# Latent attention: the memory's eight chunks prepared in every second step instead of in eight steps in a row

### What is the reference?

```python
def rms_norm_2(x, g):
    return x * lax.rsqrt(jnp.mean(x * x, axis=-1, keepdims=True) + EPS) * g

for l in range(DEPTH):                       # DEPTH = 2
    ...
    y_d = mla(ud, cos, sin, ...)             # 4 heads, 512 queries, 512 keys
    cat = jnp.concatenate([y_a, y_b, y_c, y_d], axis=-1)
    x = x + rms_norm_2(cat, g_branch[l]) @ w_out[l]
    hq = rms_norm_2(x, g_xq[l])
    mn = rms_norm_2(mem, g_mem[l])           # 256 x 1024
    q, kv = hq @ x_wq[l], mn @ x_wkv[l]
    ...
```

### Which lines change?

ScalarE squares chunk c in step 2c + 2 instead of c + 2. VectorE scales chunk c, adds its square and forms its low part in step 2c + 2 instead of c + 3. The work itself, its buffers and its semaphores stay.

```diff
@@ def side_act(act, step):
-            if 2 <= step < 2 + KC:
-                memory.square(act, step - 2)
+            if step >= 2 and step % 2 == 0 and step < 2 + 2 * KC:
+                memory.square(act, step // 2 - 1)
             if step in (10, 12, 14):
                 weights.split_high(act, base + step // 2 - 4)
@@ def side_dve(dve, step, place):
-            if place == "scores" and step == 3:
+            if place == "scores" and step == 2:
                 dve.wait_ge(sem("load_mem"), 16)
-            if place == "scores" and 3 <= step < 3 + KC:
-                memory.high_dve(dve, step - 3)
+            if place == "scores" and step >= 2 and step % 2 == 0:
+                memory.high_dve(dve, step // 2 - 1)
                 if step >= 4:
-                    memory.add(dve, step - 3)
-            if place == "end" and 3 <= step < 3 + KC:
-                memory.low(dve, step - 3)
+                    memory.add(dve, step // 2 - 1)
+            if place == "end" and step >= 2 and step % 2 == 0:
+                memory.low(dve, step // 2 - 1)
```

### What did one profiled run look like?

One profiled execution on the slowest core, in us unless ns is written; L12 is line 12 of the kernel. 1 busy time (PEld: TensorE's weight loads), 2 busy tenths in 40 slices (PEclk: granted clock), 3 DMA queues, 4 the chain that ended last, 5 costly groups with the idle time before them and its releaser, 6 DMA issues. The chain is left out here.

```text
span 3215.2 us, 38320 instructions
## 1 busy us (share of the span) xinstructions
PE 3066.1 (95%) x14320; PEld 2394.0 (74%) x14320; DVE 1623.4 (50%) x2468; ACT 1327.0 (41%) x2194; POOL 1581.0 (49%) x862
## 2 busy tenths in 40 slices
PE   8989999999998999999999988899999988989999
PEld 6766788888766678888887756688888764768887
DVE  3863357732467434775348764433324955543321
ACT  4445433333443554333343475532323257442221
POOL 5634655554764455555565443344444534344443
PEclk9999999999999999999999989999999998999999
DMA  4211233333221123333323102233333211223333
GB/s 135 67 59 47 79 101 96 98 106 105 92 69 60 52 67 99 98 99 108 105 87 97 48 20 66 60 98 99 98 104 100 67 34 33 72 73 98 99 99 105
DMA packets 73736, 265.07 MB, mean 82 GB/s; under 512 B 8656, under 2 KB 9168, under 8 KB 73168
## 3 DMA queue, kind: packets, MB, share of 16 engines
q1 hardware_dynamic: 73552, 262.62, 26.6%
HBM read 260.49 MB, written 2.10 MB: 82 GB/s over the span
## 5 line engine op out<-in xcount | busy, mean ns | idle before, releaser
L376 POOL TENSOR_TENSOR low<-raw,high 128x1024 fp32r<-128x1024 f32 x482 | 1179.7, 2449 | 1148.8 <-ACT high L367 1115.5
L391 PE MATMUL bank<-slot_r,low 128*128 128x512 f32 (+1 forms) x3648 | 1423.8, 390 | 0.0
L392 PE MATMUL bank<-slot_r,high 128*128 128x512 f32 (+1 forms) x3648 | 1423.4, 390 | 0.0
L390 PE MATMUL bank<-slot_r,high 128*128 128x512 f32 (+1 forms) x3328 | 1323.8, 398 | 44.2 <-POOL low L376 15.0
L367 ACT ACTIVATE high<-raw 128x1024 fp32r<-128x1024 f32 x482 | 507.5, 1055 | 900.4 <-PE bank L392 826.7
L392 PEld LDWEIGHTS bank<-slot_r,high 128*128 128x128 f32 x3648 | 688.6, 189 | 147.2
L391 PEld LDWEIGHTS bank<-slot_r,low 128*128 128x128 f32 x3648 | 689.7, 189 | 144.5 <-issue 5.8
L390 PEld LDWEIGHTS bank<-slot_r,high 128*128 128x128 f32 x3328 | 629.0, 189 | 214.8 <-issue 50.3
L1624 DVE SCALAR_TENSOR_TENSOR tmp<-padded,small,tmp 128x512 f32<-128x512 f32 x176 | 209.7, 1249 | 0.0
L880 POOL TENSOR_SCALAR tmp<-tmp,stat 128x512 f32<-128x512 f32 (+3 forms) x128 | 79.9, 625 | 144.9 <-DVE stat L854 119.7
L2111 DVE SCALAR_TENSOR_TENSOR slots<-padded,small,slots 128x512 f32<-128x512 f32 x128 | 132.9, 1096 | 0.0
(11 more groups left out here) (316 smaller groups left out, 3134.4 us busy)
## 6 DMA issues: line engine op xcount, KB each, us to landing
raw<-w SPq DMA_DIRECT2D x482, 512.0 KB, 3.5
slots<-x_in SPq DMA_DIRECT2D x4, 512.0 KB, 6.5
slots<-mem_in SPq DMA_DIRECT2D x2, 1024.0 KB, 4.7
out<-slots SPq DMA_DIRECT2D x8, 256.0 KB, 4.6
const<-const_in SPq DMA_DIRECT2D x1, 1095.5 KB, 10.2
padded<-p_in SPq DMA_DIRECT2D x2, 512.0 KB, 5.1
tmp<-masks_in SPq DMA_DIRECT2D x1, 512.0 KB, 11.0
small<-small SPq DMA_DIRECT2D x2, 231.5 KB, 2.9
```

Of the source, the lines that this page charges most:

```text
L376: pool.tensor_tensor(self.low[:, t % PARTS, :], self.raw[:, t % RING, :], self.high[:, t % PARTS, :].bitcast(F32), ALU.subtract).then_inc( ...
L390: pe.matmul(acc, lhs[0], rhs[1], start=first, stop=False)
L391: pe.matmul(acc, lhs[1], rhs[0], start=False, stop=False)
L392: return pe.matmul(acc, lhs[0], rhs[0], start=False, stop=last)
```

### How fast was the old version?

| | |
|---|---|
| median of 3 runs | 3219.67 us (3214.8 to 3219.79) |
| the profiled execution's own time | 3216.99 us |
| its span | 3215.2 us |
| busy share: TensorE, VectorE, ScalarE, GpSimd | 95%, 50%, 41%, 49% |
| mean granted TensorE clock | 0.984 |
| a latent attention, first maximum to last PV matmul (layer 0 of the block) | 1904.37 to 1950.62 us |

### Did it help?

The edit cost 0.65% of the run time.

The changed kernel took 3237.17 us (median of 4, 3232.93 to 3238.55), the kernel before 3217.61 us in the same comparison. The medians differ by 19.6 us, 0.61%; the comparison's own ratio is 1.0065, 95% interval 1.0053 to 1.0076, so slower, clear of the noise. The profiled execution took 3236.58 us, its span is 3234.8 us, and the instructions are the same 38320.

A forecast was written before the change was run, and what follows sets the result against it. VectorE was taken to set the pace in steps 3 to 10. Losses of 2.6, 1.2, 1.2 and 0.7 make 5.7 us per layer, about 11 for both, 10.8 after hiding: 3230.5 us, range 3223 to 3237, slower 0.80.

The forecast's parts named there:

- The loop over two steps: Latent attention, steps 3 to 10: two steps take 4.67 us instead of 3.80, about 2.6 us lost by step 10.
- The pause: Step 12, PT copy waiting for PV: square, sum and next maximum queue behind; copy to exp 3.13 us, 1.2 more.
- Step 14: Latent attention, behind the PV wait: the queueing of step 12 repeats, an estimated 1.2 us more per layer.
- Step 16: End of the latent attention: the last reciprocal waits for the eighth square, an estimated 0.7 us more per layer.
- what hides behind waits of TensorE: Both layers: a little of the about 11 us lost is hidden, leaving 10.8.
- The way to the other side: Squares done before VectorE needs them: steps 3 to 10 average 1.46 us, not 1.90; 3.5 saved per layer; 3212.7; faster 0.07.

### Why was the prediction wrong: the loop was right, the step behind the pause was too small?

The forecast was 3230.5 us (3223 to 3237), slower; the changed kernel took 3237.17. The forecast put a cost of 10.8 us on top of 3219.67; measured were 19.6 us between the medians, and 20.2 by the last PV of the two layers. Direction and the loop as its cause held, the size did not: of the 9.4 us that the stage lost beyond the forecast, step 14 holds 5.8 and the steps up to 11 hold 1.9.

**The main cause.** VectorE works its program off in order. The sum of a chunk was put in the step in which ScalarE squares that chunk, and the square stands last in ScalarE's step, behind the exponential and the PT copy. VectorE therefore stops at the sum, and the reciprocal, the next maximum and, through them, the next exponential stop behind it. With the sums alone taken one chunk later the kernel took 3210.45 us, less than the 3216.76 before; with the squares alone put into the step of the sum, and nothing spread, it took 3241.13. So the same-step wait makes the whole loss, about 26.7 us beside the spread without it, and the spread by itself saves about 6. The Trainium skill, "TensorE: Matmul & The Clock Gate", section "Architectural detail: the array is 16× 32×32, not 1× 128×128", states that ScalarE and VectorE take their queues strictly first in, first out; the rows agree: a maximum whose scores were ready stood behind a sum that waited 1.81 us.

**The loop over two steps: right in its period, its total by luck.** Forecast were 4.67 us for two steps, which had taken 3.80, and three such pairs with about 2.6 us lost by step 10. The maxima of steps 7, 9 and 11 stand 4.71 us apart (1918.51, 1923.22, 1927.93). Step 11 came 2.62 us late in one layer and 4.45 in the other, but not as three losses of 0.9. From step 7 to 9 the loss was 0.90 and 0.91 us, as forecast. From 5 to 7 it was 0.57 and 0.56, since a normalization in each step had made that pair last 5.1 us before. From 9 to 11 it was 0.06 and 0.07, since that pair had lasted 4.65 us: VectorE's scaling in step 10 took 1.18 us there instead of 0.34. Steps 0 to 5 made up the rest, 1.09 and 2.91. The pace of 1.90 us per step held in the kernel before only from step 7 to 10, and the forecast took one layer's rows for both: the kernel before reached step 11 after 22.53 us in one layer and 21.09 in the other.

**The pause: right.** At the PV pause the forecast let square, sum and the next maximum queue behind the late PT copy: 3.13 us from that copy to exponential 13. Measured were 3.17, so 1.25 more than before.

**Step 14: the term that failed.** The forecast took step 14 for a repeat of the pause and put 1.2 us per layer on it, an estimate from the same rows. Exponential 15 follows exponential 14 after 5.67 and 6.94 us instead of 2.19 and 2.20: 3.5 and 4.7 us more. The loop accounts for 1.3 of it; the rest, 2.2 and 3.5 us, is a second chain that the forecast did not follow. The blocked sum also held back the reciprocals that GpSimd needs. GpSimd's next work was the low part of a weight tile, whose end frees the ring slot; that started at 1940.47, behind the pause, instead of in it, so the DMA was issued at 1942.85 and ScalarE, which has to split that tile ahead of the last exponential, waited 3.05 and 4.32 us for it. With only that weight split moved ahead of the pause the DMA wait was gone, exponential 15 followed exponential 14 after 3.46 us, 1.3 more than before and as the loop asks, and the kernel took 3229.15 us, a cost of 12.4 beside 3216.76. That this lies near the forecast 10.8 is in part chance: by the trace of that run 4.0 of the 8.0 us that it saved came through step 14 to the last PV, the rest from a first PV at a higher clock and from outside the two stages.

**Step 16: a little too large.** For the last reciprocal, which now waits for the eighth square, 0.7 us were forecast; from exponential 15 to the last PV it took 0.32 and 0.33 us more than before.

**Not in the sum.** From the maximum of step 11 to the start of the first PV it took 0.46 and 0.47 us more than before. In one layer the first PV's 16 matmuls took 4.98 us instead of 3.65 at a lower granted clock; in the other 4.73 instead of 5.35. Over both layers that is 0.7 us, so the clock at the first PV is no main cause. The forecast also took off 0.6 us for what hides behind waits of TensorE; no run shows it.

**The way to the other side.** The forecast named 3212.7 us, 7.0 us saved, if the squares were done before VectorE needs them. The change as made did not meet that condition; one chunk of distance between square and sum does, and it saved 6.3 us (3210.45 beside 3216.76).

### What carries over to other kernels?

When work that passes from one engine to another is rescheduled, compare the places of producer and consumer within the step, not only the number of steps: moving both to the same step took away the one step of distance that had made the wait free. Then follow each blocked engine on to all whom it serves, also to those that do unrelated work behind the late one: here a sum of squares delayed a weight DMA two engines away. Spread with its distance kept, the same work gained 6 us here; spread without it, it lost about 20.

### What did the runs show of the hardware?

VectorE's scaling of a chunk takes 0.34 us, but far longer where a subtraction (L376) or a multiplication (L2380) of GpSimd runs at the same time. GpSimd and VectorE of the changed kernel, step 14:

```profile
1940.47 2.35 POOL L376 TENSOR_TENSOR low<-raw,high 128x1024 fp32r<-128x1024 f32 x1
1940.47 2.50 DVE L523 TENSOR_SCALAR slot_r<-slots,small 128x256 fp32r<-128x256 f32 x1
```

and of the kernel before, step 10:

```profile
1924.76 1.27 POOL L2380 TENSOR_TENSOR slots<-slots 128x512 f32<-128x512 f32 x1
1925.00 1.18 DVE L523 TENSOR_SCALAR slot_r<-slots,small 128x256 fp32r<-128x256 f32 x1
```

Each time the scaling ends 0.15 us behind GpSimd's operation; in the changed kernel it took 1.42 us beside the multiplication of 1.27. The Trainium skill, "SBUF — State Buffer", section "Who interferes with whom", states that a `tensor_scalar` of VectorE can run in a mode that needs the pair of ports shared with GpSimd, and that whoever issues first then holds the pair for the whole instruction while the other is blocked. These rows agree with the blocking; that the scaling ran in that mode no run shows. In step 14 of the changed kernel it cost nothing, since the square that the next sum needs came later still. In the kernel before, step 10 took 2.75 us instead of 1.90.

TensorE's granted clock moved within the stage. Windows around the first PV, before and after, the second from 1 us ahead of it (stretch, us, busy us by engine, granted clock, DMA share, GB/s):

```profile
1929.90:1933.60 3.70, 3.70 (x18) 1.16 (x17) 0.16 (x1) 0.08 (x1) 3.67 (x4) 1.00 0.00 0
```

```profile
1930.40:1936.40 6.00, 6.00 (x21) 2.14 (x21) 0.70 (x1) 0.61 (x2) 0.55 (x1) 0.69 0.00 0
```

At 1.00, that is 2.4 GHz throughout, the matmuls took 3.65 us; at a mean of 0.69 (0.72 over the PV alone), a mix of 1.2 and 2.4 GHz, they took 4.98. The change is not needed for this: in the other layer of the kernel before the first PV ran at 0.68 and took 5.35. Ahead of them TensorE had waited 1.38 us for a PT copy before the change and 0.92 us after it, so the gap just before does not tell the two apart. What set the clock was not tried.
